# Final norms of a block's first two tiles moved into the next block's second step, in a hybrid encoder kernel

## The diff under test

The norms of tiles 0 and 1 of a finished block leave the end of the next block's step 0. They stand in its step 1: on ScalarE behind the end of the gate of step 0 and the copy of the first product, ahead of the high part of the hidden rows, with one table load for all six tiles; on VectorE behind the reading of `r_2`. The scale of tile 2 goes behind the adds of part 1, and that of tile 3 behind the reading of `r_3`. SyncE stores and loads tiles 0 and 1 after part 1 of step 1, tiles 2 and 3 after part 3 and tiles 4 and 5 after part 4. Step 1 waits, ahead of the adds of part 4, for three row tiles in block 1 (four before) and for two in block 2 (four before).

```diff
-FIRST_ROWS = [3, 4, 4]
+FIRST_ROWS = [3, 3, 2]
# SyncE
-                    if edge == 1 and b and i in (1, 3):
-                        results(b, range(i + 1, min(i + 3, TILES[b - 1])))
+                    if edge == 1 and b and i in (1, 3, 4):
+                        first_tile = {1: 0, 3: 2, 4: 4}[i]
+                        results(b, range(first_tile, min(first_tile + 2, TILES[b - 1])))
...
-                if edge == 0 and b:
-                    results(b, range(2))
# ScalarE
+                if edge == 1 and b:
+
+                    act.preload_act_table_set("natural_log_exp_and_others")
+                    final_rstd(b - 1, 0)
+                    final_rstd(b - 1, 1)
                 if prev:
                     high_hidden(*prev, 1 - par)
                 if edge == 0 and b:
                     high_x(b, 4)
                 if edge == 1 and b:
-                    act.preload_act_table_set("natural_log_exp_and_others")
                     final_rstd(b - 1, 2)
                     final_rstd(b - 1, 3)
...
-                if edge == 0 and b:
-                    act.preload_act_table_set("natural_log_exp_and_others")
-                    for t in range(2):
-                        final_rstd(b - 1, t)
-                    act.preload_act_table(ACT.Silu)
# VectorE
                 dve.tensor_tensor(r_2[:, 0:h], ps[:, 1, 0:h], r_1[:, 0:h], ALU.add).then_inc(r2_read, 1)
                 if edge == 1 and b:
+                    final_scale(b - 1, 0)
+                    final_scale(b - 1, 1)
+                adds(1)
+                if edge == 1 and b:
                     final_scale(b - 1, 2)
-                    final_scale(b - 1, 3)
-                adds(1)
...
                 dve.tensor_tensor(r_3[:, 0:h], ps[:, 1, 0:h], r_1[:, 0:h], ALU.add).then_inc(r3_read, 1)
+                if edge == 1 and b:
+                    final_scale(b - 1, 3)
                 adds(3)
...
                 adds(6)
-                if edge == 0 and b:
-                    for t in range(2):
-                        final_scale(b - 1, t)
```

## What the kernel has to compute

```python
def rmsnorm(x, g):
    xf = x.astype(jnp.float32)
    y = xf * lax.rsqrt(jnp.mean(xf * xf, axis=-1, keepdims=True) + EPS) * g.astype(jnp.float32)
    return y.astype(x.dtype)

def conv_ffn(xn, prev, w_up, conv_w, w_down):      # D_MODEL 1024, D_FF 2816
    u = xn @ w_up
    uc, new = causal_dwconv(u, prev, conv_w)       # 3 taps over the rows
    a, g = jnp.split(uc, 2, axis=-1)
    return (jax.nn.silu(g) * a) @ w_down, new

# per layer
        y, f = conv_ffn(rmsnorm(x, norm2[l]), ffn_s[l], w_up[l], ffn_conv_w[l], w_down[l])
        x = x + y
    return rmsnorm(x, final_norm), ...
```

## The kernel as it stood

| | before |
|---|---|
| median of 3 runs | 2320.63 us (2320.24 to 2322.08) |
| the profiled execution's own time | 2318.33 us |
| its span | 2316.4 us |
| TensorE matmul busy | 2246.0 us, 97% |
| VectorE busy | 1718.1 us, 74% |
| GpSimd busy | 1204.9 us, 52% |
| ScalarE busy | 1007.2 us, 43% |
| mean granted TensorE clock | 0.995 of full speed |
| DMA | 412.79 MB, mean 178 GB/s |

### Profiler output for the unedited kernel

One profiled execution on the slowest core, in us unless ns is written; L12 is line 12 of the kernel. 1 busy time (PEld: TensorE's weight loads), 2 busy tenths in 40 slices (PEclk: granted clock), 3 DMA queues, 4 the chain that ended last, 5 costly groups with the idle time before them and its releaser, 6 DMA issues. The chain is left out here.

```text
span 2316.4 us, 39569 instructions
## 1 busy us (share of the span) xinstructions
PE 2246.0 (97%) x12585; PEld 2063.6 (89%) x12585; DVE 1718.1 (74%) x2534; ACT 1007.2 (43%) x1968; POOL 1204.9 (52%) x1245
## 2 busy tenths in 40 slices
PE   7999999999999998999999999999999988999998
PEld 6998889998889977999999988999999987999997
DVE  6578775477655777898988987767666687788877
ACT  4544463343534454434444445333333346444344
POOL 3654723225333458777778774444444454554552
PEclk9999999999999999999999999999999999999999
DMA  4653556544376667444444467444444447556563
GB/s 128 195 173 133 183 180 212 166 134 158 132 259 202 224 213 266 160 163 164 156 171 156 171 227 254 150 145 149 145 149 146 154 160 266 194 187 202 183 203 111
DMA packets 265749, 412.79 MB, mean 178 GB/s; under 512 B 15198, under 2 KB 188147, under 8 KB 265651
## 3 DMA queue, kind: packets, MB, share of 16 engines
q1 hardware_dynamic: 265651, 411.51, 52.7%
HBM read 313.31 MB, written 98.16 MB: 178 GB/s over the span
## 5 line engine op out<-in xcount | busy, mean ns | idle before, releaser
L1690 PE MATMUL ps<-xo,wq 128*128 128x384 f32 (+1 forms) x1848 | 599.6, 324 | 17.0 <-issue 4.6
L1691 PE MATMUL ps<-xo,wq 128*128 128x384 f32 (+1 forms) x1848 | 598.5, 324 | 0.0
L1692 PE MATMUL ps<-xo,wq 128*128 128x384 f32 (+1 forms) x1848 | 598.0, 324 | 0.0
L2566 DVE TENSOR_TENSOR resid<-resid,ps 128x512 f32<-128x512 f32 (+1 forms) x728 | 477.5, 681 | 74.9 <-PE ps L1692 44.9
L1027 POOL TENSOR_TENSOR wq<-wu_raw,wq 128x256 fp32r<-128x256 f32 x396 | 388.0, 1002 | 97.5 <-ACT wq L1150 97.5
L1690 PEld LDWEIGHTS ps<-xo,wq 128*128 128x128 f32 x1848 | 350.4, 190 | 39.5 <-issue 14.8
L1691 PEld LDWEIGHTS ps<-xo,wq 128*128 128x128 f32 x1848 | 351.1, 190 | 20.2
L1692 PEld LDWEIGHTS ps<-xo,wq 128*128 128x128 f32 x1848 | 351.3, 190 | 0.0
L2583 DVE SCALAR_TENSOR_TENSOR up_y<-up_u,params,up_y 128x768 f32<-128x768 f32 (+1 forms) x260 | 283.2, 1089 | 46.5 <-ACT up_y L1194 27.0
L536 POOL TENSOR_TENSOR wq<-wu_raw,wq 128x256 fp32r<-128x256 f32 x174 | 145.5, 858 | 288.7 <-ACT wq L1276 288.7
L1690 PE MATMUL ps<-wd_hi,hid_hi 128*128 128x512 f32 x704 | 276.3, 392 | 13.0 <-DVE resid L2566 10.3
(11 more groups left out here) (262 smaller groups left out, 4234.2 us busy)
## 6 DMA issues: line engine op xcount, KB each, us to landing
wq<-w_ops SPq DMA_DIRECT2D x176, 512.0 KB, 4.5
wu_raw<-in_w_up_dram SPq DMA_DIRECT2D x89, 512.0 KB, 4.1
w_ops<-wq SPq DMA_DIRECT2D x88, 512.0 KB, 2.6
wq<-m_ops SPq DMA_DIRECT2D x80, 512.0 KB, 3.8
wd_raw<-in_w_down_dram SPq DMA_DIRECT2D x66, 512.0 KB, 5.2
wu_raw<-in_w_in_dram SPq DMA_DIRECT2D x40, 512.0 KB, 4.9
m_ops<-wq SPq DMA_DIRECT2D x40, 512.0 KB, 3.1
x_in<-in_x_prompt_dram SPq DMA_DIRECT2D x32, 512.0 KB, 5.6
```

What stands on the lines that cost most here:

```text
L1690: pe.matmul(out, lh, rh, start=(first and n == 0), stop=False, skip_group_check=skip)
L1691: pe.matmul(out, ll, rh, start=False, stop=False, skip_group_check=skip)
L1692: last = pe.matmul(out, lh, rl, start=False, stop=end, skip_group_check=skip)
L2566: last = dve.tensor_tensor(resid[0:m, t, s], resid[0:m, t, s], ps[0:m, bank, :], ALU.add)
```

## On the chip

Slower: a run takes 0.66% more time than it did.

| | before | changed |
|---|---|---|
| median, 5 runs each | 2322.08 us (2320.24 to 2324.11) | 2334.83 us (2331.78 to 2339.97) |
| ratio, 95% interval | | 1.0066 [1.0054, 1.0078] |
| span of the profiled execution | 2316.4 us | 2329.9 us |
| TensorE matmul busy | 2246.0 us | 2245.2 us |
| span without it | 70.4 us | 84.7 us |

The kernel is slower, by 0.66% by the ratio in the table (the two medians alone differ by 12.8 us, 0.55%). TensorE does the same work; what grew is its time without work. The timeline of TensorE of the changed kernel has these rows in place of those of the earlier trace rows; columns are start us, length us, instruction and, in brackets, the idle time before it and what ended it.

What follows compares the result with a forecast made beforehand. TensorE was taken to bound these steps, starving on VectorE at both block changes. Losses of 5.1 and 5.4 us, less about 0.6, gave plus 9.9: 2330.5 us, range 2324 to 2335, with 0.82 for slower by over 0.2%.

Steps and rivals of the forecast that it cites:

- SyncE's new order: Block changes, step 1: SyncE must pass the weight load, at 1416.38 us before, before it may store tiles 2 and 3.
- The gate's Silu sooner, the waits for r_2 gone: Block's first step: Silu starts near 1397.7 us, not 1401.88; `r_2` is read some 4 us sooner and its waits vanish.
- The chain to row 2 in block 1: Norm 3 ends near 1413.5 us, weight load 1417.6, row 2's load 1419.1; row 2 lands near 1425.3, adds 5.1 us later.
- The sum of 5.1 and 5.4 us: Block 1's late adds cost 5.1 us, block 2's norm 5 behind late store 3 costs 5.4 us: 10.5 us together.
- 4.8 us from a store's issue to the freed slot: Before the change, store 3, issued at 1413.69 us, released the norm at 1418.52 us, 4.8 us later.
- transfers that collide less: Taken off the 10.5 us sum of both blocks: about 0.6 us, leaving plus 9.9 us.
- the wait that grows: Block 1: the last row is issued later, taps begin 5 us late, and TensorE's 2.99 us wait grows to match.
- The fewer rows to wait for: Block 1's adds start 5.1 us later despite needing three tiles; block 2 needs two rows, but norm 5 delays its scale.

## Review

### Why the direction was right and the size too small

**What caused the loss.** SyncE's new order did. It may store tiles 2 and 3 of the finished block only after it has passed a wait for the low parts of the next weights. The prediction had this mechanism. In the changed kernel SyncE issued nothing from 1407.1 to 1417.51 us, though tile 2 was scaled at 1411.01; store 2 left at 1418.56 and row 2 was there at 1426.08 us. With SyncE's order alone put back in the changed kernel, it took 2319.58 us, the same as before (ratio 1.0003); with SyncE's order alone moved in the kernel before, and the shorter wait for rows with it, 2327.69 us against 2319.45. That shows it from both sides; the rest of the loss comes only with both, the new order and the moved norms. (Here and below norm 2, store 2 and row 2 are those of tile 2, and so on. A norm writes into one of two slots, which the store two tiles back must have emptied: norm 4 waits for store 2, norm 5 for store 3.)

**The gate's Silu sooner, the waits for r_2 gone: right, and worth nothing.** The prediction said that with two norms out of its way the Silu of the gate starts near 1397.7 us and the waits for `r_2` vanish. Silu, at 1401.88 us before, ran at 1397.08. TensorE no longer waits for `r_2` in the second step. But tile 2's norm now waits 3.07 us for its slot and tile 2's scale stands ahead of `r_3`, so TensorE waits 0.87 and 3.19 us for `r_3`, where it was 0.17 and 1.07. With the norms moved and SyncE's order as before, the kernel took 2319.58 us: the sum was nil.

**The chain to row 2 in block 1: the right chain, with some luck in its times.** The prediction followed the norm of tile 3, the weight copy, the split, the weight load and the load of row 2. Forecast and measured: end of norm 3, 1413.5 and 1413.47; the weight load, 1417.6 and 1417.51; the load of row 2, 1419.1 and 1419.03; the adds, 1425.3 and 1426.08 us. The load of row 2 took 7.0 us and not 6.1. Two things made the close match luck. Norm 2 was put near 1410.3 us with norm 3 right behind; it started at 1407.98, as its slot came free 3.1 us after the store's issue, and norm 3 then waited 2.06 us for a store that took 5.6 us. And the changed kernel came to this point 0.9 us ahead of the kernel before, so counted from there each step of the chain is 0.9 us later than it looks.

**The sum of 5.1 and 5.4 us: this is the step that failed.** The prediction added 5.1 us for block 1 and 5.4 us for block 2, less 0.6. The shift of the same instruction between the two traces gives each term; VectorE's reading of `r_2` in step 2, before and changed, first block 1 and then block 2:

```profile
1435.68 0.55 DVE L2649 TENSOR_TENSOR r<-ps,r 128x384 f32<-128x384 f32 x1
1440.89 0.55 DVE L2647 TENSOR_TENSOR r<-ps,r 128x384 f32<-128x384 f32 x1
...
1948.33 0.45 DVE L2649 TENSOR_TENSOR r<-ps,r 128x290 f32<-128x290 f32 x1
1961.87 0.46 DVE L2647 TENSOR_TENSOR r<-ps,r 128x290 f32<-128x290 f32 x1
```

At the start the changed kernel is 0.9 us ahead, a difference that the change doesn't explain; the traces of two of the other kernels, with nothing changed up to there, are 2.8 us ahead and 0.6 us behind. At the reading in block 1 it is 5.2 us behind: the block change cost 6.1 us of VectorE's path, not 5.1. In block 2 the shift grows from 5.0 us (1911.14, 1916.17, an activation of step 0) to 13.5 us: 8.5 us, not 5.4.

The terms were too small because transfers were priced as before: 4.8 us from a store's issue to the freed slot. Behind two weight transfers of 512 KB each, store 2 took 6.4 us in block 1 and 7.4 us in block 2, and store 3 7.9 and 9.0 us. With the stores issued ahead of those transfers, still behind the same wait, store 2 took 3.1 us, and block 2 was 2.5 us shorter: most of the 3.1 us that its term lacked. In block 1 the same kernel gained 0.3 us only, as the last rows then came late; there the price of the transfers is the likely cause of the missing 1.0 us, not a shown one. The prediction had even taken off 0.6 us for transfers that collide less; they collided more.

One more step was wrong in block 1, the wait that grows. The prediction let TensorE's 2.99 us in step 2 grow; it shrank to 0.96 us. What grew is the wait for the held adds in step 1, to 8.39 us. Behind store 3 the last norm put VectorE's last reading of step 1 7.2 us late (1423.16, 1430.40), and 2.0 us of that came back, as VectorE no longer waits in step 2 for the last row (2.35 us before).

The Trainium skill's page "DMA: Bandwidth & Descriptors" says, under "Queues, rings and completion order", that a DMA engine takes up the descriptors of a ring in the order of the ring. The traces agree: the same store frees its slot 3.1 us after issue with the weight transfers behind it and 6.4 us with them ahead.

**The clock was left out of the sum.** TensorE's granted clock falls in the long idle times and is at half, 1.2 of 2.4 GHz, when work comes back. A row of the table by stretches of the changed kernel shows it (columns: us, busy us of TensorE with its instructions, the same of its weight loads, VectorE, ScalarE and GpSimd, the granted clock, DMA share, GB/s):

```profile
1428.00:1432.00 4.00, 4.00 (x14) 3.90 (x13) 2.80 (x4) 3.60 (x8) 0.00 (x0) 0.50 0.96 344
```

Here 14 matmuls fill 4 us, where 22 or 23 fit at the full clock. In block 1 this likely cost little, as VectorE was late by more: its last reading of step 1 came at 1430.40 us. The kernel before had its own dip, after the 2.99 us wait of block 1, where the changed one waits only 0.96 us; the same table for the kernel before and then for the changed kernel, 4 us later:

```profile
1436.00:1440.00 4.00, 4.00 (x15) 3.82 (x15) 2.62 (x5) 1.05 (x4) 4.00 (x6) 0.58 0.01 3
```

```profile
1440.00:1444.00 4.00, 3.56 (x18) 3.30 (x19) 3.83 (x7) 2.26 (x5) 3.18 (x4) 1.00 0.47 182
```

That gave 1.5 us back: at the reading of `r_3` just behind, the shift is 3.7 us (1440.56, 1444.22) and not 5.2. Another 1.4 us went at the start of block 2, where a matmul took 0.50 us at 1900.03 before and 0.80 us at 1903.70 in the changed kernel, so at half clock. In the kernel before the dip lies earlier (granted clock 0.76 and 0.82 from 1892 to 1900 us), where VectorE held the path; in the changed kernel it lies at 1904 to 1908 us (0.65). With SyncE's order put back the matmul there took 0.79 us as well, and that kernel was no slower. The traces of all four kernels with the norms moved lose 1.3 to 1.6 us there, and that of the kernel with only SyncE's order moved loses none; whether the norms bring it or the moment at which the clock falls, no run isolates. The Trainium skill's page "TensorE: Matmul & The Clock Gate", in "What's actually happening", says that the engine's clock has two levels, half and full, by how busy it was of late; the trace agrees, with 0.50 and 1.00 granted.

All together: -0.9, +6.1, -1.5, +1.4, +8.5 is +13.6 us, and the two profiled spans differ by 13.5. The forecast was +9.9; the medians differ by 12.8 us, and the ratio of 1.0066 is about 15 us. That the terms left out at the clock (-1.5, +1.4) cancel is luck.

**The fewer rows to wait for: right that they don't save the kernel, open what they give back.** The prediction let the adds come 5.1 us late in block 1 although they need three rows and not four, and had norm 5 hold block 2. With four rows waited for again the changed kernel took 2336.98 us, ratio 1.0075 against 1.0066, within the intervals; its one trace is 4.6 us longer, 3.0 of it in block 1. In block 2 the two rows are there in time, yet norm 5 behind store 3 ended at 1951.4 us and held the scale, the adds and TensorE, which waited 10.43 us.

### What to carry to other kernels

A queue's issuer runs its program in order: before a store or load is moved behind another wait in it, ask what that wait hangs on. Here it hung on a split, which hung on a copy, which stood behind norms that waited for the stores before. Price a transfer by what is issued just ahead of it, not by what it took in its old place: a slot came free 3.1 us after the issue of a store that went ahead of 1 MB of weights, and 6.4 us after that of one behind them. Moving such transfers to the front isn't free either: what then goes behind the weights comes late, as the last rows did. And work taken off an engine's path gains only if the next thing on it, here `r_3`, isn't held by what was moved.

### What the runs showed of the hardware

- The same 512 KB store to DRAM freed its slot between 3.1 and 9.0 us after its issue, the longer times behind weight transfers issued just ahead of it; from 1420 to 1432 us of the changed kernel, behind store 2 and store 3, the DMA engines were busy for the whole time (shares of 0.95, 1.02 and 0.96) at 328 to 418 GB/s.
- A table load of ScalarE took 1.28 us and the next activation began at once (1399.56 and 1400.85 us in the changed kernel), so each of the removed loads was worth 1.3 us of ScalarE; with the loads gone and SyncE's order as before, the kernel was no faster.
- The changed kernel's five runs lie between 2331.78 and 2339.97 us, with mean granted clocks of 0.992 and 0.989 in the fastest and the slowest. The clock goes with part of the spread only: 0.991 stands beside 2334.83 and beside 2339.28 us.
- An idle time of TensorE was not always followed by the half clock: after 2.99 us in block 1 of the kernel before the granted clock was 0.58, after 3.68 us in the kernel with the stores ahead of the weights 0.50, and after 2.60 us with SyncE's order put back 1.00.
